# Reading the first output-projection products into the residual, and splitting two more weights, ahead of the last merge combinations

### What does this kernel compute?

```python
# hybrid_mixer (end)
merged = jax.nn.sigmoid(gate_a) * y_a + jax.nn.sigmoid(gate_b) * y_b
return merged @ w_out                      # (512 x 2048) @ (2048 x 2048) on the real tokens

# reference
h = h + hybrid_mixer(rms_norm(h, norm_mix_w[l]), ...)
h = h + swiglu_ffn(rms_norm(h, norm_ffn_w[l]), w_gate, w_up, w_down)
h = rms_norm(h, norm_final_w)
```

### What was edited?

In the last merge unit (`splits=False`) VectorE reads product b11 into the residual, makes the low part of t1 and the sum for t4 before it makes the combinations, and reads product b21 between the combinations and their low part. ScalarE makes the high parts of t1 and t3 before the high part of the combinations. The loops of the output projection leave out what is made early. The work is the same in amount; only the order on VectorE and ScalarE differs.

```diff
--- before.py
+++ after.py
@@ -1089,6 +1089,8 @@
                             rows_split(OUT, 0, "b11")
                             rows_split(OUT, 0, "b21")
                             rows_split(OUT, 0, "t2")
+                            rows_split(OUT, 0, "t1")
+                            rows_split(OUT, 0, "t3")
                         act.wait_ge(S["mg_sum"], 4 * u + 4)
                         after(act, "comb_stored", 32 * u)
                         act.activation(mg_hi[:], mg[:, 0:7, :], ACT.Copy, scale=0.5).then_inc(S["merged_hi"], 1)
@@ -1120,7 +1122,7 @@
 
             for m in range(OUT_UNITS):
                 for q, what in enumerate(OUT.order(m)):
-                    if m > 0 or q > 2:
+                    if m > 0 or q > 4:
                         rows_split(OUT, m, what)
                     if m == OUT_UNITS - 1 and q == 4:
                         for t in range(TT):
@@ -1643,7 +1645,7 @@
 
                 for m in range(st.units()):
                     for q, what in enumerate(st.order(m)):
-                        if m == 0 and q < (3 if st is OUT else 2):
+                        if m == 0 and q < (4 if st is OUT else 2):
                             continue
                         if m > 0 and q == 0:
                             rows_sum(st, m, "t1")
@@ -1651,7 +1653,7 @@
                         if what == "b21":
                             rows_sum(st, m, "t2")
                         x = 7 * m + q
-                        if x >= 3:
+                        if x >= (5 if st is OUT else 3):
                             rows_read(st, (x - 3) // 7, (x - 3) % 7)
                         rows_low(st, m, what)
                         if q == 3:
@@ -1678,6 +1680,9 @@
                         if not splits:
                             rows_low(OUT, 0, "b21")
                             rows_low(OUT, 0, "t2")
+                            rows_read(OUT, 0, 0)
+                            rows_low(OUT, 0, "t1")
+                            rows_sum(OUT, 0, "t4")
                         dve.wait_ge(S["merged_sum"], FREE["merged_sum"] + 2 * u + 2)
                         dve.tensor_tensor(mg[:, M_S1, :], mg[:, M_A21, :], mg[:, M_A22, :], ALU.subtract).then_inc(S["mg_sum"], 1)
                         dve.tensor_tensor(mg[:, M_S3, :], mg[:, M_A11, :], mg[:, M_A21, :], ALU.subtract).then_inc(S["mg_sum"], 1)
@@ -1687,6 +1692,8 @@
                         dve.tensor_tensor(mg[:, M_S4, :], mg[:, M_S2, :], mg[:, M_A12, :], ALU.add).then_inc(S["mg_sum"], 1)
                     if splits:
                         split(G_MERGE + 4 * u + c + 4, c, whi_m, wlo_m)
+                if not splits:
+                    rows_read(OUT, 0, 1)
                 dve.wait_ge(S["merged_hi"], u + 1)
                 dve.scalar_tensor_tensor(mg_lo[:], mg[:, 0:7, :], 0.5, mg_hi[:].bitcast(F32), ALU.mult, ALU.subtract) \
                     .then_inc(S["merged_lo"], 1)
```

### What did one profiled run look like?

The page is one execution under the profiler, slowest core; times in us unless marked ns, Lnnn a source line. Parts: engine busy times, 40 slices in busy tenths (PEclk is TensorE's granted clock), DMA queues, the critical chain, the costliest instruction groups (busy, mean ns, idle before and its releaser), DMA issues.

```text
span 2722.7 us, 44448 instructions
## 1 busy us (share of the span) xinstructions
PE 2651.1 (97%) x17640; PEld 2422.1 (89%) x17640; DVE 1835.8 (67%) x1771; ACT 998.4 (37%) x1025; POOL 341.3 (13%) x350
## 2 busy tenths in 40 slices
PE   8999999999999999998989999999999998999997
PEld 8999988888889987887879999999999996888885
DVE  4444555555553234558888888888888887888886
ACT  4443322222222242223354444444444543333333
POOL 5000044444442420110000000000000000000000
PEclk9999999999999999999999999999999999999998
DMA  4333222223223433778425444545445449756661
GB/s 139 98 92 92 79 78 78 77 77 85 77 77 93 108 93 122 254 241 306 165 97 170 155 150 146 177 152 161 154 154 177 146 141 316 227 194 214 220 213 62
DMA packets 345654, 398.73 MB, mean 146 GB/s; under 512 B 11481, under 2 KB 300386, under 8 KB 344418
## 3 DMA queue, kind: packets, MB, share of 16 engines
q1 hardware_dynamic: 286514, 334.34, 39.1%
q10 hardware_dynamic: 59072, 63.44, 6.8%
HBM read 325.92 MB, written 71.83 MB: 146 GB/s over the span
## 4 chain that ended last, share of the span: by engine, by line
PE 92%; DVE 3%; issue 2%; DMA 1%; ACT 1%; POOL 0%; SPq 0%; DVEq 0%; ACTq 0%; POOLq 0%
PE psum L1973 34%; PE psum L2285 10%; PE psum L2283 10%; PE psum L2284 10%; PE psum L2260 6%; PE psum L2261 6%; PE psum L2262 6%; PE psum L2133 2%; PE psum L2128 1%; PE psum L1922 1%; PE psum L1950 1%; DMA w_raw<-in_w_proj_a 1%; PE psum L2112 1%; PE psum L2205 1%; DVE hq L1630 0%
## 5 line engine op out<-in xcount | busy, mean ns | idle before, releaser
L1973 PE MATMUL psum<-hn_hi,w_hi 128*128 128x264 f32 (+1 forms) x1600 | 450.4, 330 | 0.0
L1973 PE MATMUL psum<-hn_hi,w_lo 128*128 128x264 f32 (+1 forms) x1600 | 449.6, 330 | 0.0
L1973 PE MATMUL psum<-hn_lo,w_hi 128*128 128x264 f32 (+1 forms) x1600 | 449.4, 330 | 0.0
L1296 DVE TENSOR_TENSOR w_lo<-w_raw,w_hi 128x1024 fp32r<-128x1024 f32 x144 | 186.9, 1299 | 253.8 <-ACT w_hi L892 253.4
L1973 PEld LDWEIGHTS psum<-hn_lo,w_hi 128*128 128x128 f32 x1600 | 269.0, 188 | 22.7 <-issue 0.7
L1973 PEld LDWEIGHTS psum<-hn_hi,w_lo 128*128 128x128 f32 x1600 | 268.6, 188 | 22.5
L1973 PEld LDWEIGHTS psum<-hn_hi,w_hi 128*128 128x128 f32 x1600 | 269.0, 188 | 22.0 <-issue 0.2
L892 ACT ACTIVATE w_hi<-w_raw 128x1024 fp32r<-128x1024 f32 x144 | 152.0, 1057 | 371.9 <-PE psum L1973 345.5
L2260 PE MATMUL psum<-dn_hi,act_hl 128*128 128x512 f32 x616 | 242.3, 393 | 15.8 <-DVE hq L1630 14.6
L2261 PE MATMUL psum<-dn_lo,act_hl 128*128 128x512 f32 x616 | 241.5, 392 | 0.0
L2262 PE MATMUL psum<-dn_hi,act_hl 128*128 128x512 f32 x616 | 241.3, 392 | 0.0
(11 more groups left out here) (352 smaller groups left out, 6318.1 us busy)
## 6 DMA issues: line engine op xcount, KB each, us to landing
w_raw<-in_w_in SPq DMA_DIRECT2D x144, 512.0 KB, 3.9
ffn_raw<-in_w_ffn_gate SPq DMA_DIRECT2D x44, 1024.0 KB, 6.4
ffn_raw<-in_w_ffn_up SPq DMA_DIRECT2D x44, 1024.0 KB, 6.5
dn_raw<-in_w_ffn_down SPq DMA_DIRECT2D x40, 1024.0 KB, 7.3
act_hl<-act_dram SPq DMA_DIRECT2D x70, 512.0 KB, 9.3
act_dram<-comb_hi ACTq DMA_DIRECT2D x22, 896.0 KB, 4.2
act_dram<-comb_lo ACTq DMA_DIRECT2D x22, 896.0 KB, 6.2
out_raw<-in_w_out SPq DMA_DIRECT2D x16, 1024.0 KB, 9.7
```

Of the source, the lines that this page charges most:

```text
L1296: dve.tensor_tensor(wlo[s][:], raw[s][:], whi[s][:].bitcast(F32), ALU.subtract).then_inc(S["lo_ready"], 1)
L1973: ins = pe.matmul(o, lhs, r, start=kt == 0 and i == 0, stop=kt == 4 * n_chunks - 1 and i == 2)
```

### How long did it take before?

| what | value |
|---|---|
| time, median of 3 runs | 2722.36 us (2721.65 to 2724.02) |
| span of the profiled execution | 2722.7 us |
| TensorE (PE) busy | 2651.1 us, 97% of the span |
| VectorE (DVE) busy | 1835.8 us, 67% |
| ScalarE (ACT) busy | 998.4 us, 37% |
| mean granted TensorE clock | 0.990 |
| TensorE's wait for the first residual read (DVE h, L1630) | 7.6 us, once |

### Faster or slower?

About level: a run takes 0.14% more time than it did.

| kernel | median | runs | ratio to the kernel before, 95% interval |
|---|---|---|---|
| before | 2723.84 us (2720.57 to 2727.06) | 20 | |
| with the change | 2727.51 us (2723.12 to 2730.94) | 20 | 1.0014 [1.0008, 1.0020] |

The change makes the kernel slower by 3.7 us, 0.14%. The profiled execution with the change has a span of 2724.3 us.

A forecast was written before the change was run, and what follows sets the result against it. TensorE sets the pace; removing 7.6 us waiting and 2.6 us low clock would give 10 us, but the late block load caps the gain at 3.3, or 0.7 after low clock; middle 2 us less, 2720.4 us, range 2716.5 to 2723.0.

The forecast's parts named there:

- VectorE's first residual read held TensorE: After the first two output products: TensorE waits for this read at 1246.74; moving it removes 7.6 us of waiting.
- the block load behind the store of the last combinations: Second column unit's fourth block: load stays at 1260.17, DMA engines full until then; its sum waits for the landing at 1268.90.
- the second unit's first low part would bound the gain at 3.3 us: Output projection: this low part ends at 1274.5; TensorE reached that unit at 1277.8 before, so gain 3.3 us at most.
- the operand of t4 as its only new wait: Last product of the first unit, wanted at 1262.2, waits for the operand issued at 1258.97.
- the 2.6 us of low clock that the prediction allowed for: TensorE after its new waits: if the clock halves again, up to 2.6 us lost, leaving 0.7 us of gain.
- new waits of about 7 us: TensorE, at the last product of the first unit and the second unit's start: about 7 us of new waits.
- the early sum would delay the combinations by less than 1 us: VectorE, last merge unit: the extra sum should hold the combinations up by less than 1 us.
- The rival named in the prediction: Early sum and reads delay the combinations' store some 5 us and every later load: about 2728 us; chance of slower 0.04.
- The likeliest of the three chances: Whole kernel time: within 0.2% 0.81, against faster by over 0.2% 0.15 and slower 0.04.

### Why was the prediction wrong?

The prediction forecast 2 us less and no clear change (2720.4 us, 2716.5 to 2723.0); the change measured 2727.51 us against 2723.84, ratio 1.0014 [1.0008, 1.0020].

**Main cause.** Product t4, the last of the seven of the output projection's first column unit, takes over the PSUM bank of t3, so it waits until VectorE has read t3 into the residual. VectorE makes that read behind a block sum of the second unit, and this sum waits for a weight block that lands at about 1269 with or without the change. The read therefore starts at about 1271 in both (1271.11 and 1271.36). Before, TensorE had lost 7.6 us ahead of t2 and came to t4 at 1272.61, when the read had just ended, at 1272.3, and so did not wait for it. With the change it finished the product before t4 8.9 us earlier and then stood 8.81 us waiting for that read. With only this read moved ahead of the sums, the changed kernel took 2720.74 us, 6.8 below the change and 3.0 below the kernel before (ratio to before 0.9987 [0.9978, 0.9996]).

**Why it is a loss and not merely no gain.** The loss is the wait's new place. Before, the wait and the low clock behind it (13 matmuls in 5.50 us at a granted clock of 0.50) lay ahead of the point at which t4 can start, and were over when it came. With the change they lie at it: t4 starts at 1272.7, its first 12 matmuls take 5.20 us at 0.51 against 2.7 us at the full rate of 0.227 us each (5.44 us for a product of 24), and what it ends releases ScalarE at 1280.92 instead of 1278.31. These 2.6 us are 2.5 us of low clock and 0.1 us of later start (1272.72 against 1272.61), and they stay to the end of the stage (172.5 us before, 175.1 us with the change). Counted by waits it is the same: 1.43 + 8.81 = 10.2 us with the change against 7.6 before, with 2.5 us of low clock in each. The stage gives 2.6 of the 3.7 us between the medians; the rest is not located.

**Point by point.**

- That VectorE's first residual read held TensorE, and that the move would end this wait, was right: the third product followed the second without a wait.
- That the block load behind the store of the last combinations would not move was right: issue 1260.57 against 1260.17, and the sum that needs it at 1269.15 against 1268.90.
- That the second unit's first low part would bound the gain at 3.3 us was the step that failed. It assumed that t4 would be done by then, with the operand of t4 as its only new wait. A second condition, the read of t3, was left out, although the prediction quoted the late sum, and the read at 1271.11 was the next line of VectorE's timeline. That read ended at 1272.3; t4 cannot start before it, and takes 5.4 us, so the second unit could not start before 1277.7, against 1277.8 without the change. The bound was about 0, not 3.3 us, and the 2.6 us of low clock that the prediction allowed for then make a loss. The operand alone was a small wait: with the read moved ahead, TensorE stood 1.7 us before t4 and 1.4 us before the second unit.
- That new waits of about 7 us would bring the low clock was right in kind; they were 10.2 us.
- That the early sum would delay the combinations by less than 1 us was wrong: they began 2.5 us later (1243.95 against 1241.48), since GpSimd's two additions took 5.90 us instead of 2.50 beside it and the low part ahead of it. It was not what cost the time. The store that follows was issued 2.5 us later but landed no later: the load that waits for it was issued at 1258.45 against 1258.97. With the sum moved away the additions took 3.00 us and the stage 175.3 us, no shorter than the change's 175.1; the time was 2726.01 us. And with only the late block loaded earlier, the additions still took 5.01 us, and the kernel was faster than before the change.
- The rival named in the prediction, a store delayed by some 5 us and every later load with it, at about 2728 us, came close to the measured 2727.51 by luck: the loads were not later.
- The likeliest of the three chances, within 0.2%, did come out (0.14%), but on the slower side and not from the sum that the prediction gave for it.

**What the late load contributes.** With the block loaded ahead of the operand that waits for the store, and nothing else changed, the changed kernel took 2720.66 us (ratio to before 0.9989 [0.9980, 0.9998]) with a stage of 167.6 us. So either of the two links, the load or the order of the read behind it, is enough to turn the loss into a gain; both together were not run. Moving the read in the kernel before the change gave nothing (2724.89 us, 1.0005 [0.9995, 1.0014]), since TensorE was not early there. Whether any of the 1.5 us between the change and the run with the sum moved away is real stays open: their intervals overlap.

### What carries over to other kernels?

When a wait is taken out, follow the engine that it held to every later instruction and list all that releases each one, the read that frees a PSUM bank as well as the operand: the one that was "just in time" before is the next wait. On an engine that works in order, an instruction that frees a buffer should not stand behind one that waits for a DMA. A wait moved later is not neutral where a low clock follows it, because the slow matmuls then lie behind the point that sets the end.

### What did the runs show of the hardware?

VectorE and GpSimd slowed each other when both worked from SBUF. With the low part of t1 and the early sum beside them GpSimd's two additions of 128x512 took 2.60 and 3.34 us instead of 1.27 each, and VectorE's sum of 128x2048 took 3.16 us instead of 2.29.

The Trainium skill, "SBUF — State Buffer", section "Who interferes with whom", says that a VectorE instruction with two SBUF inputs contends with a GpSimd instruction that reads SBUF. The trace agrees, by the numbers above.

The rows also fit instructions that took turns, each running whole. The low part, which began first (1237.18), took its usual 2.28 us and ended at 1239.46. The first addition, begun at 1238.01, ended at 1240.61, 1.15 us after it. The sum, begun at 1239.60, ended at 1242.76, 2.15 us after that addition, and the second addition ended 1.2 us after the sum. With the sum moved away, the first addition again ended 1.15 us after the low part, and the second, with nothing beside it, took 1.30 us. This is a reading of the rows; no run was made to test it.
